# Four programs in one kernel: each core runs the one sized for its own count of past tokens and of sequences to decode

### What does this kernel compute?

```python
D_MODEL = 1024
BATCH = 1
SEQ = 1024
DEPTH = 1
DEC_BATCH = 8
DEC_SEQ = 16
PAST_LEN = 256
...
def fox_mixer(q, k, v, logf, past):
    T = q.shape[1]
    if past is None:
        c = jnp.cumsum(logf, axis=1)
        outs = []
        for i in range(T // QBLK):
            lo, hi = i * QBLK, (i + 1) * QBLK
            outs.append(fox_attend(q[:, lo:hi], k[:, :hi], v[:, :hi], c[:, lo:hi], c[:, :hi],
                                   jnp.arange(lo, hi), jnp.arange(hi)))
        return jnp.concatenate(outs, axis=1)
    past_k, past_v, past_logf = past
    P = past_k.shape[1]
    k_all = jnp.concatenate([past_k.astype(k.dtype), k], axis=1)
    v_all = jnp.concatenate([past_v.astype(v.dtype), v], axis=1)
    c = jnp.cumsum(jnp.concatenate([past_logf.astype(jnp.float32), logf], axis=1), axis=1)
    return fox_attend(q, k_all, v_all, c[:, P:], c, P + jnp.arange(T), jnp.arange(P + T))
...
def gla_block(S, inp):
    q, k, v, la = inp
    L = q.shape[2]
    b = jnp.cumsum(la, axis=2)
    tri = jnp.tril(jnp.ones((L, L), dtype=bool))
    diff = b[:, :, :, None, :] - b[:, :, None, :, :]
    decay = jnp.exp(jnp.where(tri[:, :, None], diff, -jnp.inf))
    a = jnp.einsum('bhtc,bhtsc,bhsc->bhts', q, decay, k)
    o = jnp.einsum('bhts,bhsv->bhtv', a, v) + jnp.einsum('bhtc,bhcv->bhtv', q * jnp.exp(b), S)
    b_last = b[:, :, -1:, :]
    S_new = jnp.exp(b_last[:, :, 0, :])[..., None] * S + jnp.einsum('bhsc,bhsv->bhcv', k * jnp.exp(b_last - b), v)
    return S_new, o
...
def trunk_layer(x, p, fox_past, gla_S0, conv_prev,
                w_in, b_fgate, w_a2, b_a2, g_gla, w_a_out, w_b_out, w_o, ln1_g, ln1_b,
                w_up, conv_w, conv_b, w_down, ln2_g, ln2_b, w_pl, w_plg, ln3_g, ln3_b):
    B, T, _ = x.shape
    proj = x @ w_in
    qa, ka, va, fa, qb, kb, vb, rb, a1, ga, gb = jnp.split(proj, _split_points(), axis=-1)

    qa = qa.reshape(B, T, H_A, DH_A)
    ka = ka.reshape(B, T, H_A, DH_A)
    va = va.reshape(B, T, H_A, DH_A)
    logf = jax.nn.log_sigmoid((fa + b_fgate).astype(jnp.float32))
    oa = fox_mixer(qa, ka, va, logf, fox_past)
    ya = oa.reshape(B, T, FOX_W) @ w_a_out

    la = jax.nn.log_sigmoid((a1 @ w_a2 + b_a2).astype(jnp.float32)) / GLA_TAU
    ob, S_fin = gla_mixer(qb.reshape(B, T, H_B, DK_B) * (DK_B ** -0.5), kb.reshape(B, T, H_B, DK_B),
                          vb.reshape(B, T, H_B, DV_B), la.reshape(B, T, H_B, DK_B), gla_S0)
    ob = ob * lax.rsqrt(jnp.mean(jnp.square(ob), axis=-1, keepdims=True) + LN_EPS) \
        * g_gla.astype(jnp.float32).reshape(H_B, DV_B)
    yb = (ob.astype(x.dtype) * jax.nn.silu(rb.reshape(B, T, H_B, DV_B))).reshape(B, T, GLA_V) @ w_b_out

    merged = jax.nn.sigmoid(ga) * ya + jax.nn.sigmoid(gb) * yb
    x1 = layer_norm(ALPHA * x + merged @ w_o, ln1_g, ln1_b)

    up = x1 @ w_up
    ext = jnp.concatenate([conv_prev.astype(up.dtype), up], axis=1)
    conv = conv_b + sum(conv_w[j] * ext[:, j:j + T] for j in range(CONV_W))
    conv_new = ext[:, T:]
    val, gate = jnp.split(conv, 2, axis=-1)
    ffn = (val * jax.nn.gelu(gate)) @ w_down
    x2 = layer_norm(ALPHA * x1 + ffn, ln2_g, ln2_b)

    e = (p @ w_pl) * jax.nn.sigmoid(x2 @ w_plg)
    y = layer_norm(ALPHA * x2 + e, ln3_g, ln3_b)
    return y, ka, va, logf.astype(x.dtype), S_fin.astype(x.dtype), conv_new
...
        S0_p = jnp.zeros((hp.shape[0], H_B, DK_B, DV_B), jnp.float32)
        hp, kp, vp, fp, sp, cp = trunk_layer(hp, p_prompt[i], None, S0_p, conv0_p, *lp)
        hs, k_s, v_s, f_s, s_s, c_s = trunk_layer(
            hs, p_sample[i], (cache_fox_k[i], cache_fox_v[i], cache_fox_logf[i]),
            state_gla[i], cache_ffn_conv[i], *lp)
```

### What was edited?

A class Form holds every size that depends on the count of past tiles and of sequences, and the function that builds the program takes one. Four are built: 7 tiles and no sequence (core 7), 6 tiles and none (core 6), 5 tiles and one sequence (cores 2 to 5), 1 tile and two sequences (cores 0 and 1). W is 130, 130, 146 and 164 columns, XC is 1,026, 898, 786 and 292, in 3, 2, 2 and 1 pieces. Steps that only a sequence needs are left out where there is none and run twice where there are two; the recurrence's small groups and the memory plan follow. The values come in groups of four tiles, so the last group is shorter, and with 1 tile there is one group less. Each engine reads its core's number ahead of any other instruction of the kernel and branches to one of the four programs. Inputs are padded to the largest size and loaded only as far as the form needs; outputs are gathered by the owner of each sequence.

```diff
 OWN = SEQ // CORES
-NP = SEQ - OWN
-NPT = NP // P
-HALF = NP // 2
 HALO = 2
-W = DEC_T + HALO + OWN
-SA, HA, MA = slice(0, DEC_T), slice(DEC_T, DEC_T + HALO), slice(DEC_T + HALO, W)
-SH = DEC_T + HALO
-WC = DEC_T + OWN
-PIECES = ((SA, SA), (slice(DEC_T, WC), MA))
 QF = HALO + OWN
-XC = NP + W
 FA = 32
 LOW = (32, 64, 96)
-THIRDS = ((0, 348), (348, 696), (696, XC))
-XB = W + 1
-WU = HALO + W
 LEVELS = [64, 32, 16, 8, 4, 2, 1]
-TILES = NPT + 1
...
+class Form:
+
+
+    def __init__(self, tiles, samples):
+        self.NPT, self.S = tiles, samples
+        self.NP = tiles * P
+        self.TILES = tiles + 1
+        small = max(GROUP * samples, HALO)
+        self.W = W = small + OWN
+        self.MA, self.HM = slice(small, W), slice(W - QF, W)
+        self.SA = [slice(GROUP * i, GROUP * i + DEC_T) for i in range(samples)]
+        self.HAS = [slice(a.stop, a.stop + HALO) for a in self.SA] or [slice(0, HALO)]
+        self.HA = self.HAS[-1]
+        self.NGR = len(self.HAS)
+        self.SH = GROUP if samples else HALO
+        self.G0 = [GROUP * i for i in range(self.NGR)]
+        self.WC = WC = DEC_T * samples + OWN
+        self.PIECES = [(slice(DEC_T * i, DEC_T * (i + 1)), a) for i, a in enumerate(self.SA)]
+        self.PIECES.append((slice(DEC_T * samples, WC), self.MA))
+        self.SEGS = self.SA + [self.MA] + self.HAS
+        self.XC = XC = self.NP + W
+        parts = -(-XC // 512)
+        step = 2 * -(-XC // (2 * parts))
+        self.THIRDS = [(c, min(c + step, XC)) for c in range(0, XC, step)]
+        self.XB, self.WU = W + 1, HALO + W
+        past = list(range(tiles - 1))
+        groups = -(-len(past) // 3)
+        size = -(-len(past) // groups) if groups else 1
+        self.FOX_TILES = [past[c:c + size] for c in range(0, len(past), size)]
+        self.FOX_TILES.append([tiles - 1, tiles])
+        self.VG = -(-self.TILES // 4)
+        self.NQA = NV + 4 * self.VG
+        self.NQB = self.NQA + 4
+        self.NG = self.NQB + 4
+        self.NVB = self.NG + 8
+        self.NRB = self.NVB + 8
+        self.NGA, self.NGB = self.NRB + 8, self.NRB + 16
+        self.NAO = self.NGB + 8
+        self.NBO = self.NAO + 4
+        self.NWO = self.NBO + 8
+        self.NUP = self.NWO + 8
+        self.NDN = self.NUP + 2 * NC_FF
+        self.NPL = self.NDN + NC_FF
+        self.NPG = self.NPL + 2
+        self.CHUNKS = self.NPG + KT
...
+        self.C_SCAN = cols(H_B * W)
...
+        self.C_CACHE = cols(samples * 2 * 2 * NC_FF)
...
+LAST, FEW, MID, FIRST = Form(7, 0), Form(6, 0), Form(5, 1), Form(1, 2)
+FORM = [FIRST, FIRST, MID, MID, MID, MID, FEW, LAST]
+SAMPLES = [(0, 6), (1, 7), (2,), (3,), (4,), (5,), (), ()]
+MOST_S = max(f.S for f in FORM)
+MOST_W = max(f.W for f in FORM)
+MOST_WC = max(f.WC for f in FORM)
+MOST_XC = max(f.XC for f in FORM)
+MOST_NP = max(f.NP for f in FORM)
+MOST_C = max(f.C_ALL for f in FORM)
...
+def build(nc, form, label, sem, SB_BASE, sb, ps, wts, wfa, xnat, xall, xown, pown, params, padm, clf, ck, cv, s0,
           o_y, o_k, o_v, o_vs, o_f, o_st, o_ss, o_cv):
+    NPT, NP, TILES, S, NGR = form.NPT, form.NP, form.TILES, form.S, form.NGR
+    W, WC, XC, XB, WU, SH = form.W, form.WC, form.XC, form.XB, form.WU, form.SH
+    SA, HA, HAS, MA, HM, G0 = form.SA, form.HA, form.HAS, form.MA, form.HM, form.G0
+    PIECES, SEGS, THIRDS, FOX_TILES, VG = form.PIECES, form.SEGS, form.THIRDS, form.FOX_TILES, form.VG
...
-            if n + lead in (NV + 4, NV + 6):
-                PLAN.append(("vq", n + lead, (n + lead - NV - 4) // 2))
+            if S and n + lead in (VL, VL + 2):
+                PLAN.append(("vq", n + lead, (n + lead - VL) // 2))
...
-        extra_at(18, "SQ")
-        for d, name in ((0, "SS"), (1, "SX"), (3, "ST"), (5, "SV"), (6, "SP")):
+        if S:
+            extra_at(22 if S > 1 else 18, "SQ")
+        for d, name in ((0, "SS"), (1, "SX"), (3, "ST"), (5, "SV"), (6, "SP")) if S else ():
...
             def both(n, kind, j):
 
-                o = [take(pe, kind, j, g) for g in range(3)]
+                o = [take(pe, kind, j, g) for g in range(PARTS)]
...
             def values(n, i):
 
                 g, j = i // 4, i % 4
                 w, l = [a.rearrange("p (k o) c -> p k (o c)", k=2) for a in split_weights(n)]
-                for t in range(4 * g, 4 * g + 4):
+                for t in range(4 * g, min(4 * g + 4, TILES)):
...
-                for g, tiles in enumerate(((0, 1, 2), (3, 4, 5), (6, 7))):
+                for g, tiles in enumerate(FOX_TILES):
                     o = [take(pe, "FS", 2 * j + a, g) for a in range(2)]
                     for i, t in enumerate(tiles):
                         for a in range(2):
                             r = slice(a * DH, (a + 1) * DH)
                             k = kp[r, j, t * P:(t + 1) * P] if t < NPT else kO[r, j, MA]
-                            ins = mm(o[a][:, i * QF:(i + 1) * QF], k, qO[r, j, DEC_T:W], start=True, stop=True)
+                            ins = mm(o[a][:, i * QF:(i + 1) * QF], k, qO[r, j, HM], start=True, stop=True)
...
                 o = ps[:, turn[("O", h)][0], :]
                 for i in range(2):
                     c = 2 * h + i
                     a = o[:, i * W:(i + 1) * W]
-                    for out, w, x in ((a[:, DEC_T:W], S_p[:, h, i * P:(i + 1) * P], qs[:, h, DEC_T:W]), (a[:, SA], s0t[:, h, i * P:(i + 1) * P], qs[:, h, SA]),
-                                      (a[:, MA], vM[:, c, :], AT[:, h, :])):
-                        ins = mm(out, w, x, start=False, stop=True, skip_group_check=True)
+                    mm(a[:, HM], S_p[:, h, i * P:(i + 1) * P], qs[:, h, HM], start=False, stop=True, skip_group_check=True)
+                    for q in range(S):
+                        mm(a[:, SA[q]], s0t[q][:, h, i * P:(i + 1) * P], qs[:, h, SA[q]], start=False, stop=True, skip_group_check=True)
+                    ins = mm(a[:, MA], vM[:, c, :], AT[:, h, :], start=False, stop=True, skip_group_check=True)
...
-                sp.dma_start(xpr[k], xall[:, k, :]).then_inc(s_xi[k], 16)
+                sp.dma_start(xpr[k], xall[:, k, 0:XC]).then_inc(s_xi[k], 16)
...
+def launch(nc, *args):
+
+    with ExitStack() as ctx:
+        base = (nc.sbuf_base + 31) // 32 * 32
+        sb = ctx.enter_context(nc.sbuf_tensor("sb", [P, M_ALL], F32))
+        ps = ctx.enter_context(nc.psum_tensor("ps", [P, 8, 512], F32))
+        made = {}
+
+        def sem(name):
+            if name not in made:
+                made[name] = ctx.enter_context(nc.semaphore(name))
+            return made[name]
+
+        core = nc.partition_id()
+        with nc.If(core >= 6):
+            with nc.If(core >= 7):
+                build(nc, LAST, "last_", sem, base, sb, ps, *args)
+            with nc.Else():
+                build(nc, FEW, "few_", sem, base, sb, ps, *args)
+        with nc.Else():
+            with nc.If(core >= 2):
+                build(nc, MID, "mid_", sem, base, sb, ps, *args)
+            with nc.Else():
+                build(nc, FIRST, "first_", sem, base, sb, ps, *args)
...
+    def own_columns(f, c, parts, main, halo):
+
+        gap = np.zeros((HALO, main.shape[1]), np.float32)
+        rows = []
+        for i, a in enumerate(parts):
+            rows += [a, halo if i == len(parts) - 1 else gap]
+        return np.concatenate([*(rows or [halo]), main])
+
...
+        f = FORM[c]
         lo, hi = OWN * c, OWN * (c + 1)
-        past = np.zeros((NP, D), np.float32)
+        past = np.zeros((f.NP, D), np.float32)
         past[0:lo] = xp[0:lo][::-1]
         main = xp[lo:hi]
         halo = past[0:HALO][::-1]
+        own = own_columns(f, c, [xs[i] for i in SAMPLES[c]], main, halo)
...
-    build(nc, *args)
+    launch(nc, *args)
```

More of the change, by code:

```diff
@@ L64 @@
 QUADS = P // 32
[L67 to L106, removed]
+GROUP = DEC_T + HALO
 WAKE = 4
@@ L140, in shape_constants @@
[L140 to L143, removed]
+        c[g + DT, f.C_LEVS + 4 * SH - 1] = 1.0
+        c[g:g + SH, f.C_LEVS + 4 * SH:f.C_LEVS + 5 * SH] = np.eye(SH)
+        c[g + DT:g + SH, f.C_HALO] = 1.0
+    c[:, f.C_MASKM + HALO:f.C_MASKM + QF] = np.where(s > t, NEG, 0.0)
+    c[:, f.C_MASKM:f.C_MASKM + HALO] = NEG
+    c[:, f.C_MASKS:f.C_MASKS + DEC_T] = np.where(t > s % DEC_T, NEG, 0.0)[:, :DEC_T]
@@ L144, in shape_constants @@
+    c[:H_A, f.C_SPREAD:f.C_SPREAD + P] = (t // DEC_T == s)[:H_A]
+    starts = [h * W + a.start for h in range(H_B) for a in f.SEGS]
+    c[:, f.C_SCAN:f.C_SCAN + H_B * W] = 1.0
+    c[:, [f.C_SCAN + a for a in starts]] = 0.0
+    c[:, f.C_EPS] = LN_EPS
     for g in range(P // FA):
-        c[g * FA:g * FA + H_A, C_SUM4:C_SUM4 + H_A] = np.eye(H_A)
+        c[g * FA:g * FA + H_A, f.C_SUM4:f.C_SUM4 + H_A] = np.eye(H_A)
         for row in LOW:
-            c[g * FA + H_A:g * FA + H_A + RANK, C_SUM4 + row:C_SUM4 + row + RANK] = np.eye(RANK)
@@ L149, in shape_constants @@
-    c[:, C_UM:C_UM + W] = 1.0
-    c[:, C_UM + HA.start:C_UM + HA.stop] = float(core > 0)
-    return c
```

(154 more changed lines are left out.)

615 lines of the change are left out of this document (342 added, 273 removed).

### Where does the old version spend its time?

How to read it: one execution, slowest core, us unless ns; L and a number is a source line. 1 busy time by engine, 2 the same in 40 slices (tenths; PEclk the granted TensorE clock), 3 DMA queues, 4 the chain that set the end, 5 groups by cost and what they waited for, 6 DMA issues and landing times.

```text
span 542.0 us, 10019 instructions; the slowest of 8 cores (541.0 to 542.0 us)
## 1 busy us (share of the span) xinstructions
PE 531.0 (98%) x4050; PEld 490.4 (90%) x4050; DVE 266.2 (49%) x659; ACT 202.9 (37%) x386; POOL 53.9 (10%) x148
## 2 busy tenths in 40 slices
PE   8999999999999999999999999999999999999994
PEld 4789999987889887889988999998999999999993
DVE  0632504553106677676854316224876666510366
ACT  1652667873137364456323534003300000000265
POOL 0000000000001020000001000011233433201111
PEclk9999999999999999999999999999999999999998
DMA  8961111122335431345755546886789999898841
GB/s 212 328 210 39 40 41 39 41 79 77 103 122 173 119 107 57 101 135 169 233 195 173 195 156 199 268 267 198 228 260 276 280 297 277 259 287 268 265 163 44
DMA packets 26766, 94.51 MB, mean 174 GB/s; under 512 B 3000, under 2 KB 3912, under 8 KB 26592
## 3 DMA queue, kind: packets, MB, share of 16 engines
q1 hardware_dynamic: 26720, 93.87, 55.4%
HBM read 91.53 MB, written 2.33 MB: 173 GB/s over the span
## 4 chain that ended last, share of the span: by engine, by line
PE 92%; DVE 3%; DMA 2%; ACT 2%; issue 0%; SPq 0%; POOL 0%; ACTq 0%; DVEq 0%; POOLq 0%
PE ps L577 37%; PE ps L564 8%; PE ps L1047 8%; PE ps L565 8%; PE ps L566 8%; PE ps L695 3%; PE ps L696 3%; PE ps L697 3%; DMA x_raw_raw<-xall 2%; PE ps L791 1%; PE ps L814 1%; PE ps L950 1%; PE ps L864 1%; PE ps L758 1%; PE ps L771 1%; DVE sb L1453 1%
## 5 line engine op out<-in xcount | busy, mean ns | idle before, releaser
L577 PE MATMUL ps<-sb 128*128 128x146 f32 (+3 forms) x1696 | 218.3, 288 | 0.0
L577 PEld LDWEIGHTS ps<-sb 128*128 128x128 f32 x1696 | 213.9, 189 | 1.8 <-issue 1.2
L1453 DVE SCALAR_TENSOR_TENSOR sb<-sb 128x146 f32<-128x146 f32 (+3 forms) x178 | 59.8, 390 | 42.3 <-ACT sb L1172 39.2
L1166 ACT ACTIVATE sb<-ps 128x146 f32<-128x146 f32 (+9 forms) x103 | 37.0, 377 | 89.5 <-PE ps L566 28.6
L564 PE MATMUL ps<-xp_hi_r,ring_hi_r 128*128 128x348 f32 x180 | 58.7, 326 | 1.1 <-DVE xp_lo_r L1456 1.1
L565 PE MATMUL ps<-xp_lo_r,ring_hi_r 128*128 128x348 f32 x180 | 58.0, 322 | 0.0
L566 PE MATMUL ps<-xp_hi_r,ring_lo_r 128*128 128x348 f32 x180 | 57.9, 322 | 0.0
L1456 DVE TENSOR_TENSOR ring_lo_r<-sb,ring_hi_r 128x1024 fp32r<-128x1024 f32 (+2 forms) x32 | 37.2, 1178 | 35.5 <-ACT ring_hi_r L1166 34.0
L1047 PE MATMUL ps<-sb 128*128 128x144 f32 x352 | 43.3, 286 | 0.0
L1047 PEld LDWEIGHTS ps<-sb 128*128 128x128 f32 x352 | 43.2, 190 | 0.0
L1166 ACT ACTIVATE ring_hi_r<-sb 128x1024 fp32r<-128x1024 f32 (+2 forms) x32 | 32.5, 1021 | 21.5 <-PE ps L697 10.4
(11 more groups left out here) (220 smaller groups left out, 691.9 us busy)
## 6 DMA issues: line engine op xcount, KB each, us to landing
sb<-wts SPq DMA_DIRECT2D x151, 512.0 KB, 5.0
x_raw_raw<-xall SPq DMA_DIRECT2D x8, 521.0 KB, 11.5
sb<-xnat SPq DMA_DIRECT2D x8, 448.0 KB, 3.4
sb<-params SPq DMA_DIRECT2D x1, 1382.5 KB, 18.6
sb<-xown SPq DMA_DIRECT2D x1, 584.0 KB, 19.8
o_y<-sb SPq DMA_DIRECT2D x4, 144.0 KB
sb<-wts SPq DMA_DIRECT2D x2, 256.0 KB, 7.2
sb<-ck SPq DMA_DIRECT2D x1, 512.0 KB, 5.5
```

What stands on the lines that cost most here:

```text
L577: ins = mm(out, w[:, k0 + k, :], x[:, k, :], start=(k == 0), stop=(k == nk - 1))
L1166: return act.activation(out, in_, ACT.Copy, scale=scale)
L1453: return dve.scalar_tensor_tensor(out=out, in0=in0, scalar=scalar, in1=in1, op0=op0, op1=op1)
```

### What were the times without the change?

| | core 7 | slowest core of the profiled execution |
|---|---|---|
| span | 541.3 us | 542.0 us (core 3) |
| all cores | 541.0 to 542.0 us | |
| median time of 3 runs | | 544.93 us |
| granted clock, mean | 0.996 | 0.996 |
| TensorE busy | | 531.0 us (98%) |
| VectorE, ScalarE, GpSimd busy | | 266.2, 202.9, 53.9 us |
| matmul instructions of line 577, of line 1047 | | 1,696, 352 |
| time of the chain that ended last, on TensorE | | 92% |
| DMA | | 94.51 MB, 174 GB/s over the span |

### Did it help?

The kernel now needs 2.8% more time.

The change made the kernel slower: 560.55 us (median of 4 runs, 559.34 to 561.35) beside 544.81 us for the kernel before on the same chip, a ratio of 1.0285, 95% interval 1.0269 to 1.03. All times in this document are of executions in which no die ran disturbed at a lower clock, which leaves out one of the four of the kernel with the packed store (584.91 us). The spans by core in the profiled execution are 476.4, 479.0, 550.2, 545.2, 541.9, 540.6, 536.7 and 559.5 us. Core 7, which kept its seven tiles and lost its sequence, is the slowest, as forecast, but it takes 18 us longer than before, not 29 less.

What follows compares the result with a forecast made beforehand. The prediction took columns streamed through TensorE on core 7, the slowest core, as the bound. It summed 544.9 - 27 - 5 - 1 + 3 = 514 us, then added 2 us for weights: 516 us, range 508 to 528.

Steps and rivals of the forecast that it cites:

- Core 7 decides, since its tiles and pieces stay: Whole kernel: core 7 keeps seven tiles and three pieces and sets the time; cores 2 to 5 end near 490 us.
- 16 columns less give 13.3 ns for each of 2,048 instructions, 27 us: Core 7's weight products on TensorE: about 130 columns take 111 to 112 ns each, saving 27 us.
- The sequence's own products and the shorter key pieces, 5 and 1 us: Core 7: dropping its sequence's products saves 5 us; key pieces of 342 instead of 348 columns save about 1 us.
- The choice of program by core number, guessed at 3 us at the start: Kernel start: picking one of four programs by core number adds a guessed 3 us.
- Weights near the ceiling of the DMA engines, 2 us: Weight loads: shorter instructions want 295 GB/s, against a ceiling near 304; 2 us of a possible 7 us is lost.
- The way to a slower time that was named, 549 us by instruction fetches that stall TensorE: Four programs: farther instruction fetches stall TensorE and the weight rate eats the column gain, 549 us; chance of slower 0.04.

### Why was the prediction wrong?

The prediction said 516 us (508 to 528), faster with a chance of 0.94. The time is 560.55 us. The main cause is one store whose layout the change altered: the output array of the convolution state is padded to the size of two sequences, so on cores 2 to 7 the state goes out as 5,632 pieces of 8 or 16 bytes, and the weight loads nearly stop, on the same core and, as cores 6 and 7 show, on the neighbour. On core 7 TensorE waits 38.7 us for weights, where it waited for none before. With that store packed, one whole run for each partition, and nothing else changed the kernel takes 515.04 us; with the padded store put into the kernel before and nothing else changed, 583.23 us instead of 544.72, so it takes neither four programs nor cores out of step. With small pieces on core 7 alone it takes 537.55 us, and core 6, which then stores whole runs, still waits 15.7 us for weights.

- **Core 7 decides, since its tiles and pieces stay.** Right. It is the slowest of the change and, with the store packed, at 513.2 us to 504.9 for the next. But the other cores came closer than was thought: cores 2 to 5, put near 490 us, took 500.6 to 504.9 us there, and most of that is the cost of the dispatch (below).
- **16 columns less give 13.3 ns for each of 2,048 instructions, 27 us.** Right. The up projection's 688 instructions went from 86.58 to 77.50 us, 13.2 ns each; the down projection's 352 from 43.15 to 39.32, 10.9 ns each; at these, 1,696 and 352 instructions make 26 us. Taken from eight transposes of 128 columns at 109 ns, the rate of 112 ns held.
- **The sequence's own products and the shorter key pieces, 5 and 1 us.** About right. With the packed store core 7's span fell by 28.1 us (541.3 to 513.2), in spite of 5.1 us for the choice of program (next item); take the columns' 26 from 33.2 and 7 us are left.
- **The choice of program by core number, guessed at 3 us at the start.** Somewhat low on core 7, and in the wrong place: with four copies of one program, each of the size of the kernel before, core 7 took 5.1 us more, 1.0 at the start and 4.1 at the end. Elsewhere it was unpriced: 9.9 to 15.9 us more on cores 0 to 6, and 560.66 us for that kernel beside 544.72. In the four sized programs this sets no time, because with the packed store cores 0 and 1 have over 30 us to spare and cores 2 to 5 still 8 us.
- **Weights near the ceiling of the DMA engines, 2 us.** The fear had no object: with the store packed the up projection's 688 instructions ran at 112.6 ns without a wait for weights, at more than 290 GB/s (512 KB in 16 x 112.6 = 1,802 ns). The Trainium skill, in "HBM Reference", section "Specifications (TRN2)", states about 358 GB/s for each core of a pair, and by that there was room; the trace agrees.
- **The sum held no line for what the change does to the stores.** This is the step that failed. The prediction took 27 + 5 + 1 off and put 3 and 2 on, and treated every transfer as the same bytes at the same rate or fewer. The diff turned a store of whole rows into one of 2 or 4 columns out of 6. Its 44 KB on core 7 are half of the 88 KB of before, and cost core 7 38.7 us of waits (15.8 of them from core 6's store, 22.9 from its own) and 7.6 us more, for the most part reduced clock (46.3 us between the spans of core 7 with the padded and the packed store).
- **The way to a slower time that was named, 549 us by instruction fetches that stall TensorE.** Wrong mechanism: with four copies of one program the up and the down projection took 86.58 and 43.13 us, the same as with one (86.58 and 43.15).
- **The sum itself.** The terms as printed, 544.9 - 27 - 5 - 1 + 3, make 514.9 and not 514, and 516.9 with the 2 us for weights. That the kernel with the packed store came out at 515.04 us is luck in part: the choice of program cost 2 us more than its term and the weights 2 us less.

What could have been seen before: the store's 128 x 44 pieces can be counted from its access pattern, and the profile before has only 3,000 packets of under 512 B in the whole run on core 7. 5,632 more, in one go and ahead of weights in the same queue, had to be priced. The Trainium skill, in "DMA: Bandwidth & Descriptors", section "Specifications", gives 512 B as the least transfer for full rate and a read-modify-write below it. The direction agrees here; but the packed store's runs on cores 6 and 7 are 352 bytes, below that line too, and TensorE waits 0.3 us for weights behind them on core 6 and not at all on core 7. What differs is 128 pieces of 352 bytes instead of 5,632 of 8. The whole stall divided by the pieces of one DMA engine, if the 16 share them evenly, 5,632 / 16 = 352, is an estimate of 30 us / 352 = 0.09 us for each.

What stays open: why the stall outlasts the pieces. After core 7's store of 462 us its small packets are through by about 482 us, but it moved 13 GB/s from there to 486 us and 62 GB/s to 490 us, with weight loads outstanding. Open too is whether the cost goes by the size of a piece or by the number alone (with 16-byte pieces, written by both cores of a pair at once, TensorE waited 33 to 40 us; with 8-byte pieces, written by core 7 alone, 19.9 us), and where cores 6 and 7 meet. The runs show only that core 7's store holds up core 6's loads, that core 7's first stall goes away with core 6's small pieces, and that cores 0 to 5 don't feel core 7's.

The clock: in core 7's two stalls after the change, 422 to 448 us and 462 to 492 us, TensorE was mostly idle (10.22 of 26 us and 7.13 of 30 us busy) and the granted clock was 0.71 and 0.70 on average, that is part of the time at 1.2 GHz and part at 2.4; within the first stall 16 instructions took 241 ns each and behind it 64 took 158 ns, where 112.6 ns was measured at a granted clock of 1.00.

### What carries over to other kernels?

When one program serves several sizes and its arrays are padded to the largest, count the contiguous runs of every transfer again, outputs above all: a slice of the innermost dimension turns a row into many pieces. Pack each size to the front and unpack by size outside. A DMA share near 1 beside few GB/s is the sign that loads are held up, here by small pieces; the packet counts, and the last issue before the stretch began, name the transfer, which may be the neighbouring core's: then the held-up core's own packets are few and not small. And the gain of a specialised program is that of the slowest core alone, so it should get the program that starts earliest, as was done here (core 7's products began 1.0 us late with four copies of one program, core 1's 15.9 us).

### What did the runs show of the hardware?

- Behind a 44 KB store of 5,632 pieces core 7 moved 52 GB/s on average for 30 us, and the small packets took about 20 of them; 512 KB weight loads, which land in 4.9 us in the median, took up to 29.4 us.
- Such a store on core 7 cost core 6 15.7 us of waits for weights, and the 15.8 us that core 7 waited behind core 6's store were gone with that store in whole runs; with 128 runs of 352 bytes on both cores TensorE waits 0.3 us on core 6 and not at all on core 7.
- A choice of program costs microseconds. With four copies of one program the first load goes out at 2.2 us where the program follows at once (core 7), at 5.0 to 5.7 us on cores 2 to 6 and at 11.8 us on cores 0 and 1, whose program is the last; without a choice it goes out at 0.72 us. It is not a fixed price: in the kernel with the packed store core 6's first load goes out at 2.8 us. The Trainium skill, "Advanced Engine Details and Errata", section "Control Flow Timing", puts a compare-and-branch at about 108 ns; the gaps of 3.50 and 6.10 us on core 1 are far longer, so the branch itself is the least of it. What fills them the profile doesn't show.
- From the last piece of the chain to the end of the span it was 6.4 us on core 7, whose program is the first of four copies, and 2.2 us on cores 0 and 1, whose program is the last, as in the kernel before.
